# The middle of a hybrid trunk rearranged: memory keys on token partitions, the halo selection inside the attention, shifted-kernel copies issued by SyncE

**Profiler page.** The page is one execution under the profiler, slowest core; times in us unless marked ns, Lnnn a source line. Parts: engine busy times, 40 slices in busy tenths (PEclk is TensorE's granted clock), DMA queues, the critical chain, the costliest instruction groups (busy, mean ns, idle before and its releaser), DMA issues.

```text
span 653.5 us, 11368 instructions; the slowest of 8 cores (625.3 to 653.5 us)
## 1 busy us (share of the span) xinstructions
PE 620.9 (95%) x4571; PEld 520.9 (80%) x4571; DVE 315.2 (48%) x750; ACT 224.8 (34%) x480; POOL 172.3 (26%) x217
## 2 busy tenths in 40 slices
PE   4899999999968869999999999999999999999998
PEld 1464444587555569789999999999999499999998
DVE  4948998999898425213333331005632225444200
ACT  5232785678745433334111112111022343222100
POOL 2899899999512002001000000100001020000000
PEclk9989999999997878888888888999999999999999
DMA  8944033537753008999988884899999099999200
GB/s 249 292 98 121 1 97 96 160 100 191 156 159 115 20 1 252 340 335 308 349 254 238 244 240 146 271 284 328 325 296 298 5 283 295 290 298 294 92 15 16
DMA packets 44100, 129.93 MB, mean 199 GB/s; under 512 B 4944, under 2 KB 13616, under 8 KB 44048
## 3 DMA queue, kind: packets, MB, share of 16 engines
q1 hardware_dynamic: 39344, 124.24, 62.7%
q10 hardware_dynamic: 4064, 3.79, 2.0%
q0 software_dynamic: 640, 1.18, 1.3%
HBM read 124.74 MB, written 2.62 MB: 195 GB/s over the span
## 4 chain that ended last, share of the span: by engine, by line
PE 67%; POOL 23%; DVE 5%; issue 2%; ACT 1%; DMA 1%; SPq 0%; POOLq 0%; DVEq 0%; ACTq 0%
PE PS L574 58%; PE PS L767 2%; POOL MM L345 1%; PE PS L888 1%; PE PS L848 1%; DMA XF<-xT 1%; PE PS L900 1%; POOL CPI L490 1%; POOL WI L466 1%; DVE MS L1682 1%; POOL TBI L416 1%; POOL TBR L413 1%; POOL CPR L487 1%; POOL T L464 1%; POOL WI L465 1%
## 5 line engine op out<-in xcount | busy, mean ns | idle before, releaser
L574 PE MATMUL PS<-GX,W_many 128*128 128x132 f32 (+3 forms) x1632 | 200.7, 289 | 0.0
L574 PEld LDWEIGHTS PS<-GX,W_many 128*128 128x128 f32 x1632 | 199.5, 203 | 0.0
L552 POOL TENSOR_TENSOR SQW<-SQW 128x136 f32<-128x136 f32 x35 | 16.5, 472 | 310.9 <-ACT SQW L1281 310.7
L574 PEld LDWEIGHTS PS<-HID,W_many 128*128 128x128 f32 x672 | 78.1, 196 | 0.6 <-issue 0.6
L574 PE MATMUL PS<-HID,W_many 128*128 128x132 f32 (+2 forms) x672 | 78.3, 280 | 0.0
L1327 ACT ACTIVATE CV<-SIG,PAR 128x132 f32<-128x132 f32 (+2 forms) x52 | 25.7, 494 | 128.2 <-DVE SIG L1795 93.9
L1737 DVE TENSOR_TENSOR X<-X,PS 128x134 f32<-128x134 f32 (+3 forms) x48 | 13.9, 291 | 112.5 <-PE PS L574 112.4
L653 PE MATMUL PS<-XF,W_few 128*128 128x512 f32 x128 | 58.3, 600 | 0.0
L1795 DVE TENSOR_TENSOR SIG<-PS,RE 128x134 f32<-128x134 f32 (+1 forms) x44 | 13.0, 295 | 65.6 <-PE PS L574 65.5
L653 PEld LDWEIGHTS PS<-XF,W_few 128*128 128x128 f32 x128 | 23.2, 190 | 25.0 <-issue 24.9
L1519 DVE TENSOR_SCALAR_CACHE_REDUCE JK<-SC,INT 128x1024 bf16<-128x1024 f32 x32 | 40.9, 1278 | 1.2 <-DVE SMALL L1536 0.2
(11 more groups left out here) (352 smaller groups left out, 949.6 us busy)
## 6 DMA issues: line engine op xcount, KB each, us to landing
W_many<-panels SPq DMA_DIRECT2D x160, 512.0 KB, 6.4
W_few<-panels SPq DMA_DIRECT2D x55, 512.0 KB, 5.9
XF<-xT SPq DMA_DIRECT2D x8, 512.0 KB, 11.3
u_bounce<-UP SPq DMA_DIRECT2D x4, 512.0 KB, 2.9
US<-u_bounce SPq DMA_DIRECT2D x32, 64.0 KB, 3.0
ME<-memT SPq DMA_DIRECT2D x1, 1024.0 KB, 9.1
W_val<-panels SPq DMA_DIRECT2D x2, 512.0 KB, 6.2
ME<-memT ACTq DMA_DIRECT2D x1, 1024.0 KB, 8.8
```

Of the source, the lines that this page charges most:

```text
L552: link(g.tensor_tensor(SQW[:, 0, :], SQW[:, 0, :], SQW[:, k, :], ALU.add))
L574: ins = mm(PS[rows, BANK[t], at0 + first:at0 + cols], w(k), x(k), start=(k == 0), stop=(k == kt - 1))
```

**Timings so far.**

| What | Value |
|---|---|
| median of 3 runs (lowest to highest) | 657.32 us (654.81 to 714.5) |
| profiled execution | 655.36 us |
| its span, slowest core (core 6) | 653.5 us; cores 2 to 5: 625.3 to 628.2 us |
| mean granted TensorE clock | cores 0, 1, 6, 7: 0.936 to 0.941; cores 2 to 5: 0.984 to 0.989 |
| busy, of the span | TensorE 95%, VectorE 48%, ScalarE 34%, GpSimd 26% |

**Reference program.**

```python
def even_mixer(h, w_in, w_out, q_norm, k_norm, ...):
    q, k, v, iq, ik, iw, u = jnp.split(h @ w_in, split_pts, axis=-1)
    q = rms_norm(q.reshape(B, T, A_HEADS, A_HEAD_DIM), q_norm)
    k = rms_norm(k, k_norm)
    ya = dsa_attention(q, k, v, iq.reshape(B, T, IDX_HEADS, IDX_DIM), ik, iw)
    yb = s5_mixer(u, lam_re, lam_im, log_step, b_re, b_im, c_re, c_im, d, w_glu, b_glu)
    return jnp.concatenate([ya, yb], axis=-1) @ w_out

def memory_cross_attention(h, m, w_q, w_kv, w_o, q_norm, k_norm):
    q = rms_norm((h @ w_q).reshape(B, T, X_HEADS, X_HEAD_DIM), q_norm)
    k, v = jnp.split(m @ w_kv, 2, axis=-1)
    k = rms_norm(k.reshape(B, M, X_HEADS, X_HEAD_DIM), k_norm)
    v = v.reshape(B, M, X_HEADS, X_HEAD_DIM)
    s = jnp.einsum('bthd,bmhd->bhtm', q, k).astype(jnp.float32) * (X_HEAD_DIM ** -0.5)
    p = jax.nn.softmax(s, axis=-1).astype(v.dtype)
    o = jnp.einsum('bhtm,bmhd->bthd', p, v).reshape(B, T, X_WIDTH)
    return o @ w_o
```

**Patch.**

- The memory keys are made with tokens on the partitions: the memory is the stationary operand and the weight panel the moving one. Their squares are summed by ScalarE's accumulator, the scale is one number per token and head, and eight transposes bring the keys back to features on the partitions. The weight panels of keys give their buffers free by a semaphore per head.
- The norm of the attention keys is found per token and spread by a matmul with a scaled identity; the keys are scaled earlier.
- The halo selection moves behind the first two maxima of the attention; the own selection moves ahead of two of the four scans.
- The first pair of scores is issued between the memory values and the S5 output; the second half of the values is cut in three pieces, laid between the steps of the S5 output. Later pairs of scores each come one place earlier.
- GpSimd adds up KS and then turns both parts of the state back; SyncE issues the 16 shifted-kernel copies, ahead of the panels of the gate. The four value panels have buffers of their own.

```diff
-          ("k0", [0, 0, 1, 1], 4), ("v0", [2, 3], 4), ("glu", ring(4), 2),
+          ("k0", [0, 1], 4), ("v0", [2, 3], 4), ("glu", [0, 1, 0, 1], 2),
...
-    PHASES += [(f"xq{_l}", ring(4), 4), ("v1", [0, 1], 4) if _l else ("k1", [0, 0, 1, 1], 4), (f"xo{_l}", ring(8), 4),
+    PHASES += [(f"xq{_l}", ring(4), 4), ("v1" if _l else "k1", [0, 1], 4), (f"xo{_l}", ring(8), 4),
...
                 if PREV[n] is not None:
-                    sp.wait_ge(S("acc_full"), LAST[PREV[n]] + 1)
+                    head = PREV[n] - PANEL0["k0"]
+                    if 0 <= head < XH - 1:
+                        sp.wait_ge(S("k0_panel"), head + 1)
+                    else:
+                        sp.wait_ge(S("acc_full"), LAST[PREV[n]] + 1)
+                if n == PANEL0["v0"] + 1:
+                    sp.wait_ge(S("k_ready"), 1)
                 if n == PANEL0["v0"] + 2:
-                    sp.wait_ge(S("bu"), 4)
+                    sp.wait_ge(S("bu"), 2)
...
+                if n == PANEL0["glu"]:
+                    sp.wait_ge(S("ks_d"), 1)
+                    sp.wait_ge(S("mm_zero"), 2)
+                    for s in range(S5L):
+                        for e in range(2):
+                            shifted_kernel(sp, s, e)
...
-            turn_back(0)
...
             pool.sem_inc(S("ks_d"), 1)
-            pool.wait_ge(S("mm_zero"), 2)
-            for s in range(S5L):
-                for e in range(2):
-                    shifted_kernel(pool, s, e)
+            turn_back(0)
             turn_back(1)
...
             pe.wait_ge(S("k_sq"), 1)
-            for c in range(2):
-                ins = mm(PS[HALVES[c], 4, :], ones[HB, 0:AD], KSQ[HB, c * HALF:(c + 1) * HALF], start=True, stop=True)
+            for c in range(NBLK):
+                ins = mm(PS[:, 4, c:c + 1], KSQ[HB, c * P:(c + 1) * P], ones[HB, 0:1], start=True, stop=True)
...
+            s5_input(3, U_LAST[:4])
             pe.wait_ge(S("xri"), 1)
+            pe.wait_ge(S("k_rms"), 3)
+            for c in range(2):
+                ins = mm(PS[HALVES[c], 4, :], ones[:, 0:AD], RDK[:, 4 * c:4 * c + 4, :].rearrange("p a b -> p (a b)"),
+                         start=True, stop=True)
+            ins.then_inc(S("k_ms"), 1)
+            s5_input(3, U_LAST[4:])
+            pe.wait_ge(S("k_ready"), 1)
             chunk_inputs(2)
 
...
+                n0, t = PANEL0[f"k{l}"], TILE0[f"k{l}"]
+                for h in heads:
...
+                            ins = mm(PS[:, BANK[t + c], h * P:(h + 1) * P], ME[l][:, k, c * P:(c + 1) * P], WB[n0 + h][:, k, :],
+                                     start=(k == 0), stop=(k == KT - 1))
+                        if h == XH - 1:
+                            ins.then_inc(S("acc_full"), 1)
+                    if l == 0 and h < XH - 1:
+                        ins.then_inc(S("k0_panel"), 1)
+
+            def memory_values(l, c, ks=range(KT)):
                 n0, t = PANEL0[f"v{l}"], TILE0[f"v{l}"] + c
-                open_acc(t)
-                for k in range(KT):
+                if ks[0] == 0:
+                    open_acc(t)
+                for k in ks:
                     if k % 2 == 0:
                         open_panel(n0 + k // 2)
...
             pe.wait_ge(S("ks"), 2)
-            for k in range(KT):
-                pe.wait_ge(S("me_sq"), k + 1)
-                ins = mm(PS[:, 6, 0:M], ones, MSQ[:, k, :], start=(k == 0), stop=(k == KT - 1))
+            for c in range(2):
+                for k in range(KT):
+                    if c == 0:
+                        pe.wait_ge(S("me_sq"), k + 1)
+                    ins = mm(PS[:, 6, c:c + 1], MSQ[:, k, c * P:(c + 1) * P], ones[:, 0:1], start=(k == 0), stop=(k == KT - 1))
             ins.then_inc(S("me_ss"), 1)
...
             memory_keys(0, range(XH // 2, XH))
-
-            pe.wait_ge(S("RM"), 1)
             pe.wait_ge(S("ks"), 8)
-            for c in range(2):
-                ins = mm(PS[:, 4, c:c + 1], RM[0:1, c * P:(c + 1) * P], ones[0:1, 0:1], start=True, stop=True)
...
-            memory_values(0, 1)
-
-            def memory_key_squares(l, b):
-                pe.wait_ge(S("kn_sq"), l + 1)
-                for c in range(2):
-                    ins = mm(PS[:, b + c, :], ones, KN[l][:, c * HALF:(c + 1) * HALF], start=True, stop=True)
-                ins.then_inc(S("kn_ms"), 1)
-
-            pe.wait_ge(S("bu_taken"), 2)
-            memory_key_squares(0, 6)
...
                             ins.then_inc(S("s_full"), 1)
 
+            pe.wait_ge(S("bu_taken"), 2)
+            pe.wait_ge(S("k_low"), 32)
+            score_pair(0)
+            pe.wait_ge(S("acc_free"), TILE0["k0"] + 2)
+            pe.wait_ge(S("mm_in0"), S5L * 16)
+            pe.wait_ge(S("mm_in1"), S5L * 16)
+            for e in range(2):
+                for j in range(4):
+                    for q in range(4):
...
+            pe.wait_ge(S("ys"), 2)
...
+            memory_values(0, 1, range(5, KT))
+
...
-            score_pair(0)
             t0, n0 = TILE0["glu"], PANEL0["glu"]
             pe.wait_ge(S("gelu"), 4)
...
             for m in range(KT):
                 n = n0 + m // 2
                 if m == 4:
...
+            score_pair(3)
             turn(2)
-            score_pair(3)
+            weigh(0, near)
             turn(3)
-            weigh(0)
+            weigh(0, far)
+            halo_scores()
             turn(4)
-            weigh(2)
+            weigh(2, near)
             turn(5)
-            halo_scores()
+            weigh(2, far)
             turn(6)
-            weigh(4)
+            weigh(4, near)
             turn(7)
+            weigh(4, far)
             turn(8)
             weigh(6)
             weigh(AH)
+            pe.wait_ge(S("masked"), AH + 1)
+            turn_keys(0)
 
 
             pe.wait_ge(S("ya"), 2)
...
                 for m in range(KT):
+                    if ph == "dn0" and m == 1:
...
-            memory_key_squares(1, 4)
             down("dn0", "up0")
...
-            a.activation(KR[:], PS[:, 4, :], ACT.Sqrt, bias=epsc, scale=1.0 / AD).then_inc(S("k_rms"), 1)
+            a.activation(rk, PS[:, 4, 0:NBLK], ACT.Sqrt, bias=epsc, scale=1.0 / AD).then_inc(S("k_rms"), 1)
...
+            act.wait_ge(S("k_rms"), 2)
+            for c in range(NBLK):
+                ins = a.activation(RDK[:, c, :], ident, ACT.Copy, scale=rk[:, c:c + 1])
+            ins.then_inc(S("k_rms"), 1)
...
+            act.wait_ge(S("k_ready"), 1)
+            act.dma_start(KI[LOW, HALF:T], KI[HB, HALF:T]).then_inc(S("k_low"), 16)
+            act.dma_start(KI[HB, 0:HALF], KI[LOW, 0:HALF]).then_inc(S("k_low"), 16)
...
+            a.activation(rMT, PS[:, 6, 0:2], ACT.Sqrt, bias=epsc, scale=1.0 / D).then_inc(S("me_rms"), 1)
+            halo_search(6)
...
+            def key_square(l, i):
+
+                c = i // XH
+                src = KT_[:, c, :] if l else PS[:, BANK[TILE0["k0"] + c], :]
+                a.activation(KT_[:, c, i % XH * P:(i % XH + 1) * P] if l == 0 else RS[:, 0:P],
+                             src[:, i % XH * P:(i % XH + 1) * P], ACT.Square, accum_out=ksum[:, i:i + 1]).then_inc(S("kt_rms"), 1)
+
+            def key_rms(l):
+
+                act.wait_ge(S("kt_rms"), 9 * l + 2 * XH)
+                for c in range(2):
+                    ins = a.activation(kf[:, XH * c:XH * (c + 1)], ksum[:, XH * c:XH * (c + 1)], ACT.Sqrt,
+                                       bias=meps[:, c:c + 1], scale=1.0 / P)
+                ins.then_inc(S("kt_rms"), 1)
+
+            def take_keys(l):
+
+                act.wait_ge(S("xk_gain"), 2)
...
+                for b in range(2):
+                    a.activation(XK[l][:, 2 * b:2 * b + 2, :].rearrange("p a b -> p (a b)"), PS[:, 4 + b, :], ACT.Copy,
+                                 scale=gains[:, 1 + l:2 + l]).then_inc(S("xk_ready"), 1)
+
+            act.wait_ge(S("acc_full"), TILE0["k0"] + 2)
+            act.wait_ge(S("bu"), 4)
...
+            for i in range(2 * XH):
+                key_square(0, i)
+            key_rms(0)
             act.wait_ge(S("scanned"), 2)
             decays(2)
             halo_search(2)
-            act.wait_ge(S("rmt"), 1)
...
-            memory_key_rms(0, 6)
...
             exps(0)
-            for m in range(KT):
+            output(0)
+            exps(1)
+            for m in range(1, 4):
                 output(m)
-                if m == 1:
-                    exps(1)
+            exps(2)
+            output(4)
+            output(5)
+            exps(3)
+            output(6)
+            output(7)
             act.dma_start(ME[1][:], A["memT"].rearrange("(k p) m -> p k m", p=P)).then_inc(S("me_in1"), 16)
-            exps(2)
             for i in range(AH + 1):
-                if i + 3 <= AH:
-                    exps(i + 3)
                 take_turned(i)
+                if i + 4 <= AH:
+                    exps(i + 4)
             act.wait_ge(S("o_full"), AH // 2)
```

(144 more changed lines are left out.)

140 lines of the change are left out of this document (49 added, 91 removed).

**Forecast.** TensorE, busy 95% of the span, was taken to bound the kernel, with gains only where it waits in the middle: 657.3 - 9 (waits) - 1.5 (less work) = 646.8; predicted 646.5 us, range 637 to 655.

**Effect.**

| | before | changed |
|---|---|---|
| time, median of 4 executions | 656.51 us (654.81 to 714.5) | 635.12 us (622.14 to 725.0) |
| profiled execution | 655.36 us | 622.14 us |
| its spans, cores 0, 1, 6, 7 | 652.4 to 653.5 us | 618.5 to 620.4 us |
| its spans, cores 2 to 5 | 625.3 to 628.2 us | 616.2 to 619.7 us |

The account below looks back on a forecast made before the run.

Parts of the forecast that it names:

- 9 from TensorE's waits in the middle: Between 175 and 250 us TensorE stands still for 15.1 us; the new order was to win 9 of them.
- 1.5 from less work: On TensorE, two sums of key squares go, 1.88 us each; transposes, scale spreading and smaller matmuls add 2.3; net 1.5 less.
- The forecast's likeliest outcome (0.56): Whole kernel: a time within 2% of before, chance 0.56; faster by over 2% had 0.38, slower 0.06.
- may last longer or shorter: Granted clock, 0.81 from 250 to past 400 us on the slowest cores, could change in length; widest part of the range.
- The halo selection leaves the path to the first maximum: On VectorE in the middle, 8.4 us or more leaves that path; first maximum at 181 to 184 us, before 195.05.
- The waits of 4.8 and 4.0 us go: TensorE's waits for the first maximum (4.8 us) and a normalized head (4.0): the first should go, and most of the second.
- With the issues on SyncE, GpSimd ends its second turn near 165 us: Shifted-kernel copy issues, about 9 us, leave GpSimd, so turning back the state's second part ends near 165, before 172.9.
- The rest of the waits stays: Beyond the 9 of 15.1 us won, TensorE still waits for ScalarE's copies and the halo selection before the first normalized head.
- The other side, SyncE holding up the panels of the gate: SyncE waits for the kernel sum before fetching gate panels; late panels and copies cost TensorE say 16 us: 663; slower, 0.06.

**Why the prediction was right or wrong.**

The time forecast was 646.5 us, range 637 to 655, with a gain of 10.5 us: 9 from TensorE's waits in the middle, 1.5 from less work. Measured were 635.12 us in the median and 622.14 in the profiled execution, so the direction was right and the size was not. No execution took 635 us: the median lies halfway between one at 623.0, with no core at the lower clock, and one at 647.3, with two. So that the median fell just below the range, and not inside it, was the draw of these executions. The forecast's likeliest outcome (0.56) was a time within 2%, and the schedule alone, about 7 us or 1.1%, would have been that.

**The main cause of the measured 0.949 is the granted clock, and the term that failed is the one for it.** The forecast named a clock that "may last longer or shorter" as the widest part of the range, and then gave it 9.5 us down and 8.5 up. Here it was a step: a core had a stretch of about 160 us at 0.81 or it had none, and the stretch cost 27.3 us (653.5 against 626.2 us for two cores of one execution of the kernel before). In later runs one stretch more moved the end by 18 to 28 us. In the profiled execution of before four cores had one, in that of the changed kernel none. Of the 33.1 us between the two spans 26 or so are this stretch, and 7 are the schedule (626.2 to 619.3 us on a core at full clock in both). The page before let this be seen: cores 2 to 5 ended 24 to 28 us ahead of the rest.

Does the change keep the cores out of that clock? Shown is that it does not in general. On two chips of later comparisons the changed kernel's mean clock over all cores was 0.902, that of before 0.907, and the medians of whole executions were 687.8 and 694.2 us, of before 680.6 and 680.3: the measured 0.949 did not come again. A stop of TensorE of 4.2 us put back ahead of the output projection left the mean clock at 0.900, but it came where the cores were already at the low clock. Why the first comparison had four cores in the stretch in the profiled execution of before, and none in two of the five recorded of the changed kernel, stays open: it may be chance, or the new order may keep cores out where they are near the edge of it. No later run had the mostly full clock of the first comparison, so this could not be tested.

The Trainium skill ("TensorE: Matmul & The Clock Gate", Part 1) tells of a peak-current limiter that takes a die to 13/16 of its clock once three of its cores run dense matmuls. The level agrees with the 0.81 of the rows.
**The schedule's gain was of the right kind and smaller, about 7 to 8 us.** At equal mean clock the changed kernel ends 7.8 us (0.986), 4.1 (0.94, the least sure), 8.6 (0.90) and 6.9 us (0.86) earlier, 6.9 in the first comparison, where 10.5 were forecast. Of the two terms, the 9 us of waits measured 8.1 (22.8 to 14.7 us, core 2) and 6.5 in the median of the cores, and the 1.5 us less work came out as about 0.7 us more.

- *The halo selection leaves the path to the first maximum, which comes at 181 to 184 us instead of 195.* It came at 184.20, and it bought nothing. With two maxima taken and the selection made, VectorE still waits 6.7 us for the next scores, as TensorE gets to them only at 199.8. Put back ahead of the first maximum, the selection cost nothing (619.5 against 619.1 us on two full-clock cores each). Moved alone in the kernel before, it brought nothing (ratio 1.002): the first normalized head then waits behind it. This is the step that failed in the reasoning on the schedule. It treated an earlier result as an earlier end, without asking which engine would be ready to use it.
- *The waits of 4.8 and 4.0 us go, because scores are made earlier.* Both went, and this is where the gain is. With only the old order inside the attention put back, the 3.96 us wait returned, the stretch from the first transpose to the output projection went from 26.2 to 37.3 us, and the kernel took as long as before (675.5 against 675.2 us at equal clock, ratio 0.998). Whether this order would win as much without the rest of the change was not run.
- *With the issues on SyncE, GpSimd ends its second turn near 165 us.* It ended at 176.1, before at 172.8 on the same core. The first turn had been moved behind the kernel sum and met VectorE's selection for the own tokens, and the second began only at 166.8, as it waits for VectorE. The issues do matter: back on GpSimd they cost 5.4 us at the start of the output projection, and about 3 us at the end. Both are less than their 9.1 us; the turn that follows them is shorter, 7.7 us instead of 12.8, as it no longer runs beside the selection.
- *The rest of the waits stays.* What stayed was not what was named. The waits for ScalarE's copies fell from 3.1 to 0.9 us. Instead the S5 output waits 5.4 us for banks that hold the unscaled memory keys, and the first scores 2.0: new waits that came with the change and that the forecast did not have. The matmuls behind them ran at a low clock (3.64 instead of 1.96 us for the S5 output), about as much as the vanished stops give back in the attention.
- *TensorE has 1.5 us less to do.* It has about 0.7 us more. The key matmuls took 14.8 instead of 14.2 us in the first layer and 14.7 instead of 14.3 in the second; two sums of squares (1.88 us each) and 0.6 us of small matmuls went; transposes (1.04 twice) and the spread scale (1.08) came, and the sums of the attention keys' squares take 1.94 instead of 1.08.
- *The other side, SyncE holding up the panels of the gate.* It did not happen. SyncE issued the copies from 149.7 to 165.7 us, and the gate's matmuls at 194.4 had no wait for a panel.

**What to carry to other kernels.**

Before a time is forecast, compare the cores: where their spans fall in groups of different clock, the distance between the groups is what one step costs, and that step belongs in the forecast as a case with its own time, not as width. Read a change of schedule on cores of equal clock. An earlier result is worth only what the engine that uses it was waiting for; list for each moved item who comes next in that engine's order, and which buffers its producers still hold.

**What the runs showed of the hardware.**

- The clock of 0.81 came to pairs of cores (0 and 1, 2 and 3, and so on) and not to dies. In the first comparison and on two later chips it came in stretches of about 160 us, and it ended while TensorE was fully busy: core 6 of before left it near 410 us. On the third later chip the stretches broke up into shorter pieces (core 4 of the kernel with the old attention order had means of 0.81 to 0.92 over each 20 us from 280 to 500 us). On the three later chips most cores had mean clocks near 0.90, in the first comparison most cores of the changed kernel had 0.98 or more. The same program took 622 to 725 us in five executions of the first comparison and 672 to 696 us in eight on two later chips.
- VectorE and GpSimd slow each other where both read two tensors in SBUF. A scan of 128x1024 took 3.24 us instead of 2.29, an operation on two tensors 2.11 instead of 1.28, and GpSimd's steps up to 3.13 instead of 1.26; a VectorE operation with one tensor took 0.80 instead of 0.75. The Trainium skill ("SBUF — State Buffer", Who interferes with whom) states that a VectorE instruction with two SBUF inputs contends with a GpSimd instruction that reads SBUF, and the trace agrees.
- Sixteen copies of a strided kind took GpSimd 9.1 us to issue and SyncE 16.0 us. The slower queue was the better place: no matmul of the gate, whose panels SyncE fetched after them, waited for a panel.
